# Conv and x-tile steps moved into the attention loop, causal mask applied as a product

## The edit

The mask is no longer added to the scores by a matmul; the exponentials of the unmasked scores are multiplied by a 0/1 mask on VectorE. `attention` takes a generator and runs one step of it after every third (conv) or second (x-tile) unit: the conv passes 0 and 1 go into the first group's attention, 2 and 3 into the second's, and the next stage's 16 x-tiles into the third's. In the last stage the K/V outputs (`kv_tail`) come before the third attention, and the two cache copies at a stage's end are issued one behind the other. The generator steps end at the `yield` lines.

```diff
--- before.py
+++ after.py
@@ -253,7 +253,7 @@
         return bank(k).bitcast(BF16)
 
     ident = mem.alloc("ident", [128, 128], BF16)
-    maskb = mem.alloc("maskb", [128, 256], BF16)
+    mask2 = mem.alloc("mask2", [128, 2, 256], BF16)
     epsb = mem.alloc("epsb", [128, 1], F32)
     g_attn_sb = mem.alloc("g_attn_sb", [128, 8], F32)
     g_mlp_sb = mem.alloc("g_mlp_sb", [128, 8], F32)
@@ -266,13 +266,13 @@
     S.op("pool", f_asel(tmpf[:, 0:128], tmpf[:, 0:128], [[-1, 128]], ALU.not_equal, 1.0, 0, 1),
          reads=["tmpf"], writes=["tmpf"])
     S.op("dve", f_copy(ident[:], tmpf[:, 0:128]), reads=["tmpf"], writes=["ident"])
-    NEG = -30000.0
-    S.op("pool", f_memset(tmpf[:], 0.0), reads=["tmpf"], writes=["tmpf"])
-    S.op("pool", f_asel(tmpf[:, 0:128], tmpf[:, 0:128], [[-1, 128]], ALU.is_ge, NEG, 0, 1),
+    S.op("pool", f_memset(tmpf[:], 1.0), reads=["tmpf"], writes=["tmpf"])
+    S.op("pool", f_asel(tmpf[:, 0:128], tmpf[:, 0:128], [[-1, 128]], ALU.is_ge, 0.0, 0, 1),
          reads=["tmpf"], writes=["tmpf"])
-    S.op("pool", f_asel(tmpf[:, 128:256], tmpf[:, 128:256], [[1, 128]], ALU.is_ge, NEG, 0, -1),
+    S.op("pool", f_asel(tmpf[:, 128:256], tmpf[:, 128:256], [[1, 128]], ALU.is_ge, 0.0, 0, -1),
          reads=["tmpf"], writes=["tmpf"])
-    S.op("dve", f_copy(maskb[:], tmpf[:]), reads=["tmpf"], writes=["maskb"])
+    S.op("dve", f_copy(mask2[:, 0, :], tmpf[:]), reads=["tmpf"], writes=["mask2"])
+    S.op("dve", f_copy(mask2[:, 1, :], tmpf[:]), reads=["tmpf"], writes=["mask2"])
     S.op("sp", f_dma(g_attn_sb[:], g_attn.rearrange("(k p) -> p k", p=128), slow=True),
          writes=["g_attn_sb"], dma="ld_ga")
     S.op("sp", f_dma(g_mlp_sb[:], g_mlp.rearrange("(k p) -> p k", p=128), slow=True),
@@ -491,7 +491,7 @@
                                psv[:, 0:512].rearrange("p (c h e) -> p c h e", c=2, h=4)),
                  reads=[bk(b_)], writes=["Vc"])
 
-    def attention(g, st):
+    def attention(g, st, filler=None, every=3):
         d = DIL[g]
         nblk = 16 // d
         units = []
@@ -510,29 +510,30 @@
             cnt["s"] += 1
             ps = spair(sb_)
             stok = "pairS%d" % sb_
-            for hh in range(2):
-                rows = slice(hh * 64, hh * 64 + 64)
-                q_ap = QT[rows, p, c * 128:(c + 1) * 128]
-                if has_prev:
+            if has_prev:
+                for hh in range(2):
+                    rows = slice(hh * 64, hh * 64 + 64)
                     if j == 0:
                         kprev = KTh[g][rows, p, rho * 128:(rho + 1) * 128]
                         ktok = "KTh%d" % g
                     else:
                         kprev = KTc[rows, p, (c - 1) * 128:c * 128]
                         ktok = "KTc"
-                    S.op("pe", f_mm(ps[:, hh, 0:128], kprev, q_ap, True, False, skip=True),
+                    S.op("pe", f_mm(ps[:, hh, 0:128], kprev, QT[rows, p, c * 128:(c + 1) * 128], True, True),
                          reads=["QT", ktok], writes=[stok])
-                S.op("pe", f_mm(ps[:, hh, 128:256], KTc[rows, p, c * 128:(c + 1) * 128], q_ap, not has_prev, False,
-                                skip=True), reads=["QT", "KTc"], writes=[stok])
-                lo_ = 0 if has_prev else 128
-                S.op("pe", f_mm(ps[:, hh, lo_:256], ident[:], maskb[:, lo_:256], False, True, skip=True),
-                     reads=["ident", "maskb"], writes=[stok])
+            for hh in range(2):
+                rows = slice(hh * 64, hh * 64 + 64)
+                S.op("pe", f_mm(ps[:, hh, 128:256], KTc[rows, p, c * 128:(c + 1) * 128],
+                                QT[rows, p, c * 128:(c + 1) * 128], True, True),
+                     reads=["QT", "KTc"], writes=[stok])
             pt = cnt["pt"] % NPT
             cnt["pt"] += 1
             lo = 0 if has_prev else 128
             if CFG.get("att", 9) >= 2:
                 S.op("act", f_act(PT[pt][:, :, lo:256], ps[:, :, lo:256], AF.Exp, scale=0.125),
                      reads=[stok], writes=["PT%d" % pt])
+                S.op("dve", f_tt(PT[pt][:, :, lo:256], PT[pt][:, :, lo:256], mask2[:, :, lo:256], ALU.mult),
+                     reads=["PT%d" % pt, "mask2"], writes=["PT%d" % pt])
             state[u] = (pt, has_prev)
 
         def emit_PV(u):
@@ -572,6 +573,11 @@
                 emit_S(u)
             if u - LAG >= 0:
                 emit_PV(u - LAG)
+            if filler is not None and u % every == every - 1:
+                next(filler, None)
+        if filler is not None:
+            for _ in filler:
+                pass
         if st < 3:
             S.op("pool", f_copy(KTh[g][:].rearrange("p q (r m) -> p q r m", r=d),
                                 KTc[:].rearrange("p q (r m) -> p q r m", r=d)[:, :, :, (nblk - 1) * 128:nblk * 128]),
@@ -586,8 +592,10 @@
         for cc in range(2):
             bB = proj_chunk(2304 + cc * 128, 512, ct * 512, xtk)
             S.op("act", f_acopy(Bsb[cc][:], bank(bB)), reads=[bk(bB)], writes=["Bsb%d" % cc])
+            yield
             bC = proj_chunk(2560 + cc * 128, 512, ct * 512, xtk)
             S.op("act", f_acopy(Csb[cc][:], bank(bC)), reads=[bk(bC)], writes=["Csb%d" % cc])
+            yield
             bH = proj_chunk(2816 + cc * 128, 512, ct * 512, xtk)
             u = ubuf[cc]
             S.op("dve", f_tt(u[:, 2:514], bank(bH), Csb[cc][:], ALU.mult),
@@ -607,6 +615,23 @@
                 S.op("sp", f_dma(convp.rearrange("j c -> c j")[cc * 128:(cc + 1) * 128, :], u[:, 512:514], slow=True),
                      reads=["ubuf%d" % cc], dma="stcp")
             S.op("pool", f_copy(u[:, 0:2], u[:, 512:514]), reads=["ubuf%d" % cc], writes=["ubuf%d" % cc])
+            yield
+
+    def conv_gen(st, cts):
+        for ct in cts:
+            yield from conv_pass(st, ct)
+
+    def xt_gen(st):
+        if st < 3:
+            for ct in range(4):
+                for s4 in range(4):
+                    sub = ct * 4 + s4
+                    t0 = (st + 1) * 2048 + sub * 128
+                    xtile(xp[t0:t0 + 128, :], sub * 128, "xnT%d" % ct)
+                    yield
+        else:
+            xtile(xs[:, :], 0, "xnT0")
+            yield
 
     def kv_tail():
         for sub in range(16):
@@ -630,32 +655,20 @@
     for ct in range(4):
         xtiles_prompt(0, ct)
     for st in range(CFG["nst"]):
-        for g in range(CFG.get("ng", 3)):
+        for g in range(3):
             for ct in range(4):
                 group_proj(g, ct)
-            if CFG.get("upto", 9) >= 2:
-                v_transposes(g)
-            if CFG.get("upto", 9) >= 3:
-                attention(g, st)
+            if g == 2 and st == 3:
+                kv_tail()
+            v_transposes(g)
+            if g == 0:
+                attention(g, st, conv_gen(st, (0, 1)), 3)
+            elif g == 1:
+                attention(g, st, conv_gen(st, (2, 3)), 3)
+            else:
+                attention(g, st, xt_gen(st), 2)
             d2d_chunk()
-        if CFG.get("upto", 9) < 5:
-            continue
-        if st == 3:
-            kv_tail()
-        conv_pass(st, 0)
-        conv_pass(st, 1)
-        if st < 3:
-            xtiles_prompt(st + 1, 0)
-        else:
-            xtile(xs[:, :], 0, "xnT0")
-        conv_pass(st, 2)
-        if st < 3:
-            xtiles_prompt(st + 1, 1)
-        conv_pass(st, 3)
         d2d_chunk()
-        if st < 3:
-            xtiles_prompt(st + 1, 2)
-            xtiles_prompt(st + 1, 3)
     while d2d_next[0] < NSB and CFG["d2d"]:
         d2d_chunk()
```

## What the kernel has to compute

```python
def dilated_group_attn(q, k_ctx, v_ctx, q_idx, dilation, n_keys):
    idx = q_idx[:, None] - dilation * jnp.arange(n_keys, dtype=jnp.int32)[None, :]
    valid = idx >= 0
    idx = jnp.maximum(idx, 0)
    k_g = jnp.take(k_ctx, idx, axis=1)
    v_g = jnp.take(v_ctx, idx, axis=1)
    s = jnp.einsum("bthd,btkhd->bhtk", q, k_g).astype(jnp.float32) * (HEAD_DIM ** -0.5)
    s = jnp.where(valid[None, None], s, -jnp.inf)
    lse = jax.nn.logsumexp(s, axis=-1)
    p = jnp.exp(s - lse[..., None])
    o = jnp.einsum("bhtk,btkhd->bthd", p.astype(v_ctx.dtype), v_g)
    return o, jnp.transpose(lse, (0, 2, 1))
...
    # in mixing_sublayer
    u = gate_c * h
    cctx = jnp.concatenate([past, u], axis=1)
    y = conv_w[0] * cctx[:, 0:t]
    for j in range(1, CONV_K):
        y = y + conv_w[j] * cctx[:, j:j + t]
    conv_out = gate_b * y
```

## The kernel as it stood

| | |
|---|---|
| time before, median of 2 runs | 5198.77 us (5123.96 to 5273.59) |
| the profiled execution's own time | 5118.22 us |
| its span, slowest core | 5116.7 us |
| TensorE matmul, busy | 3720.3 us (73%) |
| ScalarE, VectorE, GpSimd, busy | 1216.4, 997.1, 987.3 us |
| chain that ended last, by engine | TensorE 60%, DMA 18%, VectorE 8%, issue 5%, ScalarE 4% |
| mean granted TensorE clock, of full speed | 0.822 |

### One profiled run, no edit

How to read it: one execution, slowest core, us unless ns; L and a number is a source line. 1 busy time by engine, 2 the same in 40 slices (tenths; PEclk the granted TensorE clock), 3 DMA queues, 4 the chain that set the end, 5 groups by cost and what they waited for, 6 DMA issues and landing times.

```text
span 5116.7 us, 71450 instructions; the slowest of 8 cores (5070.9 to 5116.7 us)
## 1 busy us (share of the span) xinstructions
PE 3720.3 (73%) x24565; PEld 2202.7 (43%) x24892; DVE 997.1 (19%) x1799; ACT 1216.4 (24%) x2938; POOL 987.3 (19%) x1715
## 2 busy tenths in 40 slices
PE   3992895697498611576787878787878787878787
PEld 2441442343244311343454545454545454545455
DVE  3222223222321201341111111111111111111111
ACT  2221322232232101231222222222222222222222
POOL 1010001001000011232222323232222222222222
PEclk9776977796688855558898989898989898989898
DMA  5354324243324359951101010101010101010100
GB/s 115 67 104 110 76 66 112 68 111 81 96 68 112 98 18 130 234 206 38 48 25 48 25 48 25 48 25 48 25 48 25 48 25 48 25 48 25 48 25 29
DMA packets 134557, 341.18 MB, mean 67 GB/s; under 512 B 46912, under 2 KB 83776, under 8 KB 128576
## 3 DMA queue, kind: packets, MB, share of 16 engines
q1 hardware_dynamic: 117056, 224.13, 13.6%
q10 hardware_dynamic: 2304, 87.30, 8.6%
q0 software_dynamic: 14848, 25.17, 4.2%
HBM read 291.10 MB, written 157.92 MB: 88 GB/s over the span
## 4 chain that ended last, share of the span: by engine, by line
PE 60%; DMA 18%; DVE 8%; issue 5%; ACT 4%; SPq 2%; POOL 2%; DVEq 0%; ACTq 0%; POOLq 0%
PE pp L161 49%; PE pp L160 8%; DMA xt<-xp 4%; DMA kvc<-ck 4%; DMA NZt<-NZ 4%; PE pp L165 3%; DVE xtB L188 3%; DMA yp<-xtB 3%; DVE xtB L198 2%; SPq L212 2%; ACT junkB L176 1%; DMA cvT<-cvo 1%; DMA ubs<-sconv 1%; SPq L211 1%; ACT xn L176 1%
## 5 line engine op out<-in xcount | busy, mean ns | idle before, releaser
L161 PE MATMUL pp<-xn1T,w_up_sb 128*128 128x256 bf16 (+1 forms) x8448 | 1133.6, 280 | 225.5 <-ACT hr L176 224.0
L161 PE MATMUL pp<-w_down_sb,h1T 128*128 128x512 bf16 x3929 | 1073.9, 395 | 253.3 <-POOL h1T L188 238.3
L161 PEld LDWEIGHTS pp<-xn1T,w_up_sb 128*128 128x128 bf16 x8448 | 837.4, 101 | 541.4 <-issue 270.1
L188 POOL TENSOR_TENSOR h1T<-hr 128x256 bf16<-128x256 bf16 (+1 forms) x1056 | 670.7, 640 | 1696.7 <-ACT hr L176 1658.7
L161 PE MATMUL pp<-xnT,w_in_sb 128*128 128x512 bf16 (+1 forms) x3200 | 701.3, 380 | 52.7 <-DVE sQT L180 43.5
L176 ACT ACTIVATE hr<-pp 128x256 bf16<-128x256 f32 (+1 forms) x1056 | 391.8, 380 | 1400.0 <-PE pp L161 1056.0
L161 PEld LDWEIGHTS pp<-w_down_sb,h1T 128*128 128x128 bf16 x4160 | 410.9, 101 | 565.2 <-issue 314.3
L161 PEld LDWEIGHTS pp<-xnT,w_in_sb 128*128 128x128 bf16 x3264 | 320.9, 101 | 428.2 <-issue 87.7
L188 DVE TENSOR_TENSOR xtB<-xtB,pp 128x512 f32<-128x512 f32 x260 | 178.8, 688 | 1593.5 <-PE pp L161 1583.4
L165 PE MATMUL pp<-ident,xn 128*128 128x128 bf16 x1040 | 105.6, 263 | 401.9 <-DVE xn L193 401.9
L161 PE MATMUL pp<-w_out_sb,attnT 128*128 128x512 bf16 x1008 | 246.8, 382 | 72.3 <-DVE xtB L188 66.0
(11 more groups left out here) (104 smaller groups left out, 2509.1 us busy)
## 6 DMA issues: line engine op xcount, KB each, us to landing
kvs<-ck ACTq DMA_DIRECT2D x16, 4080.0 KB, 30.9
xt<-xp SPq DMA_DIRECT2D x64, 512.0 KB, 3.9
kvc<-ck SPq DMA_DIRECT2D x16, 2048.0 KB, 10.3
xtB<-xp SPq DMA_DIRECT2D x32, 1024.0 KB, 4.9
yp<-xtB SPq DMA_DIRECT2D x32, 1024.0 KB, 3.9
NZ<-osb SPq DMA_DIRECT2D x192, 130.0 KB, 1.8
NZt<-NZ SPq DMA_DIRECT2D x32, 780.0 KB, 6.4
kvc<-ck SPq DMA_DIRECT2D x16, 1024.0 KB, 11.2
```

The costliest lines, as they stand in the source:

```text
L161: return lambda e: e.matmul(out, lhsT=lhsT, rhs=rhs, start=start, stop=stop)
L188: return lambda e: e.tensor_tensor(out=out, in0=in0, in1=in1, op=op)
```

## A guess before measuring

TensorE was taken to bound attention, DMA the time between stages. Per stage -161 - 19 + 41 + 26 + 160 + 10 = +57 us, three times +171, then +20: from 5118 to 5310 us, range 5190 to 5420.

## Timing with the edit

Change in run time: +2.5%.

The changed kernel is slower. Over the executions that compare, the ratio to the kernel before is 1.0254, 95% interval [1.022, 1.0289], about 130 us. The executions of the changed kernel that are left in took 5258 to 5274 us, the profiled one 5262.76 us.

What follows compares the result with a forecast made beforehand.

Steps and rivals of the forecast that it cites:

- the step that decided the forecast: X-tiles in the third attention: each load follows the previous output pair's store, so TensorE waits the whole tile; +160 us a stage.
- 12 us were forecast for a tile: X-tile inside the third group's attention: 12 us from load issue back to next issue, 10 beyond its two units.
- 161 us between attention and the next projections: Conv and 16 x-tiles after a stage's third attention, TensorE mostly idle: the change takes away 161 us per stage.
- Ten us were added for copies that fall together: Cache copies that now fall together may cost 10 us per stage.
- Conv was put at 41 us of matmuls: Attention loops: 192 conv matmuls add 41 us; VectorE chain ahead of mask products stalls 3.3 us for each of 8, 26 us.
- The mask was the term that failed: Attention: two mask matmuls of ten go in 96 units, at 0.1 us each, saving 19 us per stage.
- The last stage was to be level: Last stage, without prompt tiles, about level; two cache copies then fall on the start of the sample part, +20 us.
- The strongest way to the other side: If loads, ScalarE and attention overlap, a tile costs 7 us, each stage saves about 23 us: 5050 us; chance of faster 0.12.

## Afterwards

### Why the prediction was right

It said slower, 5310 us and between 5190 and 5420; the kernel took 5258 to 5274 us, 1.0254 [1.022, 1.0289] of the kernel before.

**The main cause.** Each x-tile, once inside the third group's attention, became a serial chain through the sync engine, DMA, ScalarE, VectorE and TensorE, because its load is issued behind the store of an output pair that itself needs the transposes of the tile before. The trace shows a pitch of 10.8 us a tile with TensorE idle 8.47 of it. With the loads alone issued two tiles ahead, the pitch fell to 5.5 us and the kernel from 1.0254 to 0.9832 of the kernel before; with the tiles taken out of the attention, to 0.9861. So this chain cost about 200 us, more than the whole loss. That was the step that decided the forecast, and it held.

Strict program order is what the mechanism needs. The Trainium skill, page "PSUM — Partial Sum Buffer", section "Engine vs sequencer instructions", says that the queues of ScalarE, VectorE and GpSimd are strictly first in, first out and that matmuls start in program order; the changed kernel's trace agrees: a tile's transposes wait 8.47 us for VectorE, and the next unit's score matmuls, whose Q and K had been ready since the projections, start only behind them. For the sync engine it is that trace alone that shows it: in 43 of the 48 tiles the load follows the store by 0.4 us.

**Sizes, term by term, for a stage.** The forecast was 57 us more a stage; 41 were measured (124 over three stages).

- 12 us were forecast for a tile; in the second stage it was 10.8. From the load's issue it took 3.8 us to ScalarE (forecast 4.1), 1.9 to VectorE, 0.9 to the transposes and 0.9 through them (1.1), and 3.2 back to the next load's issue, through two units, exponentials, products and the copy (an estimate of 4). The term was 1.2 us a tile too large, 19 us a stage or some 60 us over 48 tiles.
- 161 us between attention and the next projections were to go, and went. The prediction did not ask how much of that the interleave had to buy: with only the cache copies moved behind the x-tiles, and nothing interleaved, the kernel before became 0.9845 of itself, about 80 us faster. Ten us were added for copies that fall together; no run shows that price.
- Conv was put at 41 us of matmuls and 3.3 us of stall for each of 8 channels, 67 us. In the second stage the first two attentions grew from 79 to 149 us with conv and the mask product in them, 70 us more. A stall measured 5.0 us, and the clock in the second of these attentions was 0.72; there a conv matmul took 0.38 us (35.9 us for 95) and not 0.213. The stall was forecast for the mask products; TensorE in fact waited for the output copy, which stands behind the conv chain in the same VectorE order (23.6 us in that attention, against 0.2 us for a product). With conv in blocks behind the attention the kernel was 1.1 points faster, about 55 us, or 14 us a stage.
- The mask was the term that failed: two of ten matmuls less in 96 units were to save 19 us a stage. Changed alone, the mask made the kernel slower, 1.0066 [1.0041, 1.0092], about 34 us. The sum took 1.0 us for every unit from one stretch at a granted clock of 1.00. But attentions of the same kernel before also ran at 0.50 and took 47.5 us instead of 31.5. With the product, TensorE waited for the output copy behind the products, the clock was 0.53 to 0.55 over each of the twelve attentions, and they took 457 us together where it had been 462 (on the slowest core of each trace). Averaged over the eight cores it was 457 against 442. So nothing of the 19 us a stage was saved, and where most of the 34 us lies is open.
- The last stage was to be level, with 20 us more at the start of the sample part, for the cache copies. Both parts together grew by 19 us on the slowest cores of the two traces, but by 3 us averaged over the eight cores, so this term is not shown.

The strongest way to the other side, a tile of 7 us and 5050 us in all, is about what the kernel with its loads ahead does: 5.5 us and 5025 to 5078 us. (By the terms of the main sum, with its 20 us for the last stage, that way comes to some 5070 us.) The direction and the chain were rightly reasoned. That the time came within 1% is in part luck: 19 us a stage too much for the tiles and 19 us a stage of saving by the mask that did not come cancel each other, and of some 190 us forecast about 130 came.

On the clock, the same stretch of attention shows both levels: 1.00 in the kernel before, where TensorE never idled, and 0.50 with the mask product, where it was busy 53% of the time. The Trainium skill, page "TensorE: Matmul & The Clock Gate", section "HAM oscillation — how this bites in real kernels", tells of a kernel that waited some 3 to 5 us for DMA between short bursts of matmuls and was throttled again after each wait. This case is not the same: the lower level came with waits of 1.2 us on average for VectorE, the longest 1.5, and in another attention of the kernel before it came with no wait at all.

**What is open.** With conv and x-tiles both taken out of the attention loops, and run in blocks behind them, the kernel is at 0.9738 [0.9675, 0.9801] of the kernel before: 5.2 points below the changed kernel, of which the tiles alone give 3.9 and conv alone 1.1. Of that kernel's gain over the kernel before, 1.7 points are left beside the mask product and the order of the copies; that they come from running conv and x-tiles in separate blocks instead of in turns is argued, not shown. Open too is what sets the clock's level in attention, and where most of the 34 us that the mask product costs alone are lost.

### What to carry to other kernels

Before moving work into a loop, write down for each engine what stands ahead of it there, the engine that issues the DMAs too: a second buffer does not prefetch anything if the load is issued behind a store that depends on the present step. Splitting the load from its use, two steps ahead, turned this change from 2.5% slower to 1.7% faster. And before counting a matmul as saved on a full TensorE, look at what its replacement adds to the way from one matmul to the next that needs it, and read the price of a unit from several stretches: here the same attention cost 31.5 us at one clock and 47.5 at the other.

### What the runs showed that was not expected

- Taking a fifth of the matmuls out of attention and putting one VectorE product of 0.42 us in the path halved the granted clock where it had been 1.00 and slowed a unit there from 1.0 to 1.3 us; where it had been 0.50 already, a unit went from 1.5 to 1.3 us. All in all the attentions took about as long as before (457 us for the twelve, against 462 on the slowest core).
- The kernel before ran one attention at 0.50 with TensorE never idle (264 matmuls in 40 us, 660 to 700 us, in the second stage), while its neighbours of the same kind in that stage, with nearly the same V transposes and short waits ahead of them, ran at 1.00. So the clock stayed at the lower level through 40 us of short matmuls without a gap.
- The fastest kernel of the study has the mask product, the copies last, and conv and x-tiles in blocks behind the attentions: 0.9738 [0.9675, 0.9801], with mean granted clock 0.81, lower than the kernel before (0.82 to 0.83).
